# Pruned semaphore waits, with one wait of each instruction carried inside it

**Profile.** How to read it: one execution, slowest core, us unless ns; L and a number is a source line. 1 busy time by engine, 2 the same in 40 slices (tenths; PEclk the granted TensorE clock), 3 DMA queues, 4 the chain that set the end, 5 groups by cost and what they waited for, 6 DMA issues and landing times.

```text
span 4368.1 us, 77411 instructions; the slowest of 8 cores (4341.6 to 4368.1 us)
## 1 busy us (share of the span) xinstructions
PE 3689.4 (84%) x24348; PEld 1964.0 (45%) x24348; DVE 2203.3 (50%) x3788; ACT 1973.4 (45%) x3990; POOL 1181.5 (27%) x1098
## 2 busy tenths in 40 slices
PE   4888788888888888699797979289997799999998
PEld 3444444444444444455454545134443344444443
DVE  5466766666666666556767577422222222222212
ACT  5777777777777777333333323012221122221311
POOL 1344544454444444232232323121111000000000
PEclk9999999999999898799898989599998899999999
DMA  6100200020001000211111110473223935454441
GB/s 172 13 6 6 25 6 6 6 25 6 7 11 21 6 7 6 31 17 10 18 16 18 14 17 2 73 115 107 85 75 107 168 77 126 78 131 82 112 72 68
DMA packets 211018, 212.99 MB, mean 49 GB/s; under 512 B 107520, under 2 KB 181760, under 8 KB 210560
## 3 DMA queue, kind: packets, MB, share of 16 engines
q0 software_dynamic: 155072, 79.31, 14.7%
q1 hardware_dynamic: 55552, 128.73, 9.0%
HBM read 241.17 MB, written 46.14 MB: 66 GB/s over the span
## 4 chain that ended last, share of the span: by engine, by line
PE 66%; issue 10%; DVE 9%; ACT 6%; DMA 6%; POOL 2%; DVEq 0%; ACTq 0%; POOLq 0%; SPq 0%
PE psf L336 65%; DVE arena L363 7%; ACT arena L344 5%; DMA arena<-w_gate_up 3%; POOL arena L363 2%; DVE arena L374 1%; ACT arena L350 1%; PE psf L340 1%; DMA arena<-w_in 1%; DMA arena<-w_proj_b 1%; DMA obT_d<-arena 0%; DMA arena<-x 0%; DVE arena L352 0%; DVEq L253 0%; DVE arena L368 0%
## 5 line engine op out<-in xcount | busy, mean ns | idle before, releaser
L336 PE MATMUL psf<-arena 128*128 128x512 bf16 (+3 forms) x22126 | 3528.0, 313 | 512.7 <-DVE arena L363 250.5
L336 PEld LDWEIGHTS psf<-arena 128*128 128x128 bf16 x22126 | 1814.7, 104 | 2119.1 <-issue 912.5
L363 DVE TENSOR_TENSOR arena<-psf,arena 128x512 bf16<-128x512 f32 (+3 forms) x1584 | 1057.3, 684 | 1651.6 <-PE psf L336 1035.6
L363 POOL TENSOR_TENSOR arena<-arena 128x512 f32<-128x512 f32 (+3 forms) x769 | 899.9, 1180 | 1896.5 <-DVE arena L363 1314.8
L344 ACT ACTIVATE arena<-psf 128x512 f32<-128x512 f32 (+2 forms) x1266 | 642.5, 537 | 1185.4 <-PE psf L336 1089.6
L350 ACT CAST arena<-psf 128x512 bf16<-128x512 f32 (+1 forms) x1440 | 719.0, 552 | 589.9 <-PE psf L336 507.0
L344 ACT ACTIVATE arena<-arena 128x512 f32<-128x512 f32 (+1 forms) x807 | 530.6, 722 | 257.1 <-DVE arena L363 235.0
L363 DVE TENSOR_TENSOR arena<-arena,psf 128x512 f32<-128x512 f32 (+2 forms) x640 | 367.8, 599 | 153.0 <-ACT arena L344 103.9
L363 DVE TENSOR_TENSOR arena<-arena 128x256 bf16<-128x256 bf16 (+4 forms) x547 | 278.7, 531 | 142.4 <-ACT arena L344 119.7
L384 POOL DMA_DIRECT2D arena<-w_gate_up x48 | 42.0, 878 | 864.4 <-PE psf L336 836.8
L336 PE MATMUL psf<-arena,ones_b 128*128 128x128 bf16 (+1 forms) x940 | 208.6, 274 | 70.4 <-DVE arena L363 58.9
(11 more groups left out here) (26 smaller groups left out, 284.2 us busy)
## 6 DMA issues: line engine op xcount, KB each, us to landing
arena<-w_gate_up POOLq DMA_DIRECT2D x40, 1024.0 KB, 13.5
arena<-x SPq DMA_DIRECT2D x64, 512.0 KB, 4.8
arena<-x_d SPq DMA_DIRECT2D x64, 512.0 KB, 4.3
arena<-w_in POOLq DMA_DIRECT2D x84, 256.0 KB, 6.7
x_d<-arena SPq DMA_DIRECT2D x32, 512.0 KB, 2.9
out<-arena SPq DMA_DIRECT2D x32, 512.0 KB, 2.7
oaT_d<-arena SPq DMA_DIRECT2D x64, 128.0 KB, 1.8
arena<-oaT_d SPq DMA_DIRECT2D x8, 1024.0 KB, 6.9
```

The lines of the kernel that those rows point to most:

```text
L336: P.emit("pe", lambda e: e.matmul(out, lhsT=lhsT, rhs=rhs, start=start, stop=stop), reads=reads, excl=excl, cost=c)
L363: P.emit(eng, lambda e: e.tensor_tensor(out=out, in0=in0, in1=in1, op=op), reads=reads, writes=writes, excl=excl, cost=_vc(eng, out))
```

**Timings so far.**

| what | value |
|---|---|
| time, median of 3 runs | 4373.95 us |
| the profiled execution | 4369.6 us, with a span of 4368.1 us |
| busy, share of the span | TensorE 84%, VectorE 50%, ScalarE 45%, GpSimd 27% |
| chain that ended last, by engine | TensorE 66%, issue 10%, VectorE 9%, ScalarE 6%, DMA 6% |
| 1000 to 1500 us (delta rule) | TensorE busy 407.93 us, ScalarE 379.66, VectorE 336.68; granted clock 0.94 |
| 2300 to 2700 us (attention) | TensorE busy 337.01 us, VectorE 280.75, ScalarE 130.30; granted clock 0.94 |
| 3600 to 4000 us (FFN) | TensorE busy 390.91 us of 400; granted clock 1.00 |

**Task.**

```python
h = rms_norm(x, norm1_w[i])
proj = h @ w_in[i]                       # 10768 columns, split into the parts below
dq, dk, dv, dz, db, da, aq, ak, av, ga, gb = jnp.split(proj, splits, axis=-1)
qkv = jax.nn.silu(causal_depthwise_conv(jnp.concatenate([dq, dk, dv], axis=-1), conv_w[i]))
...
o_a = gated_delta_rule(q, k, v, g, beta)             # chunked, 8 heads x 128
o_a = rms_norm(o_a, dn_norm_w[i]) * jax.nn.silu(dz)
y_a = o_a @ w_proj_a[i]
...
o_g, lse_g = dilated_window_attention(...)           # 3 groups (window, dilation) x 4 heads
o_b = jnp.sum(alpha[..., None] * jnp.stack(outs), axis=0)
y_b = o_b @ w_proj_b[i]
x = x + (jax.nn.sigmoid(ga) * y_a + jax.nn.sigmoid(gb) * y_b) @ w_out[i]
h2 = rms_norm(x, norm2_w[i])
gate, up = jnp.split(h2 @ w_gate_up[i], 2, axis=-1)
x = x + (jax.nn.silu(gate) * up) @ w_down[i]
return rms_norm(x, final_norm_w)
```

**Modification.**

`finalize` now walks all instructions in their recorded order and keeps, for each engine, what values of all semaphores it already knows to be reached. A wait also teaches the engine what the awaited instruction's engine knew when that instruction was issued, so a wait that follows from another is dropped. The candidates are taken by falling scheduled end (`fin`). Of the waits kept, the one with the latest scheduled end is attached to the instruction itself; the others stay `wait_ge` instructions, in reversed order ahead of it. Transfers (`ins.dma`) carry none, since `EMBED_DMA` is False. The order of the work on each queue and the increments are the same.

```diff
+EMBED_DMA = False
...
@@ -240,25 +243,51 @@
         fin = [d for d in dlast if d is not None]
         lists = self.lists
         nwaits = {e: 0 for e in self.ENGS}
+        known = {e: {} for e in self.ENGS}
+        vc = {}
+        for ins in self.order:
+            kn = known[ins.eng]
+            cand = {}
+            for d in ins.deps:
+                key = id(d.sem)
+                if kn.get(key, 0) < d.val and (key not in cand or cand[key].val < d.val):
+                    cand[key] = d
+            wl = sorted(cand.values(), key=lambda d: -getattr(d, "fin", 0.0))
+            kept = []
+            for d in wl:
+                key = id(d.sem)
+                if kn.get(key, 0) >= d.val:
+                    continue
+                kept.append((d.sem, d.val))
+                kn[key] = d.val
+                for k2, v2 in vc[id(d)].items():
+                    if kn.get(k2, 0) < v2:
+                        kn[k2] = v2
+            ins.waits = kept
+            if ins.sem is not None:
+                snap = dict(kn)
+                snap[id(ins.sem)] = ins.val
+                vc[id(ins)] = snap
+        self.known_final = known
 
         def run(engname, eng):
-            seen = {}
             for ins in lists[engname]:
-                need_ = {}
-                for d in ins.deps:
-                    key = id(d.sem)
-                    if seen.get(key, 0) < d.val and (key not in need_ or need_[key][1] < d.val):
-                        need_[key] = (d.sem, d.val)
-                for key, (sm_, vl_) in need_.items():
+                wl_ = list(ins.waits)
+                emb = None
+                if wl_ and (EMBED_DMA or not ins.dma):
+                    emb = wl_.pop(0)
+                for (sm_, vl_) in reversed(wl_):
                     eng.wait_ge(sm_, vl_)
-                    seen[key] = vl_
                     nwaits[engname] += 1
                 r = ins.fn(eng)
+                if emb is not None:
+                    r._wait_ge(emb[0], emb[1])
                 if ins.sem is not None:
                     r.then_inc(ins.sem, 16 if ins.dma else 1)
             if engname == "sp":
+                kn = known["sp"]
                 for d in fin:
-                    if seen.get(id(d.sem), 0) < d.val:
+                    if kn.get(id(d.sem), 0) < d.val:
                         eng.wait_ge(d.sem, d.val)
 
         with nc.Block() as block:
```

More of the change, by code:

```diff
@@ L24 @@
     __slots__ = ("eng", "fn", "deps", "odeps", "dma", "need", "sem", "val", "cost", "seg", "idx",
-                 "prio", "nrem", "succ", "fin")
+                 "prio", "nrem", "succ", "fin", "waits")
     def __init__(self, eng, fn, dma):
```

**Estimate beforehand.** No engine is full in the delta rule, whose chain hops between engines with issue between; TensorE fills the FFN. Gains of 80 us (delta rule), 20 (attention) and 5 (last two stages), together about 105, gave 4270 us, between 4150 and 4360.

**Outcome.** The edit saved 0.99% of the run time.

The kernel took 4327.98 us in the median, against 4373.95 us before; the ratio is 0.9901, with a 95% interval of 0.9874 to 0.9927. The change makes the kernel 1.0% faster, 43 us by the ratio (46 by the two medians), where 104 us were forecast.

What follows compares the result with a forecast made beforehand.

Steps and rivals of the forecast that it cites:

- The mechanism and its direction: Between engines: a separate wait standing between release and work is worth about 0.06 to 0.11 us; waits satisfied earlier give nothing.
- The attention stage: Attention: TensorE carries 86% of the chain in a like stretch, issue 2.4%; perhaps 20 us of its 800 gained.
- The last two stages: The two stages at the end of the kernel: a gain of 5 us.
- The delta rule: Delta-rule stage: 9% of roughly 1750 us, or 160 us, counted half for TensorE's order and other chains: 80 us.
- the count: Delta-rule stretch of 30 us: some 35 pieces of issue, each losing 0.08 us, so 2.8 us or 9%.
- The strongest way to the other side: Matmuls on TensorE: a carried wait holds the weight load, 0.1 us on about 1500 releases, costing 150 us, giving 4420 us.
- the likeliest case: Whole kernel: faster by over 2%, chance 0.59, against 0.36 for within 2% and 0.05 for slower.

**Why the prediction was right or wrong.**

The main cause of the 1.0%: a wait that rides inside an instruction shortens the hand-over from one engine to the next (from the end of the awaited instruction to the start of the waiting one), where the waiting engine had been idle. From TensorE to VectorE it fell from 175 to 38 ns, from VectorE to TensorE from 146 to 57, and from VectorE to GpSimd, where several separate waits had stood in a row, from 206 to 80. With the embedding alone, nothing pruned, the kernel took 0.988 of the time before (0.982 to 0.995); with the pruning alone, nothing embedded, the delta rule lost 5 us and the attention 7 of their 1737 and 986. The Trainium skill (Perfetto Trace Analysis, section DVE / Act Engine Instruction) draws an instruction's own wait in a queue behind the sequencer, which is by then free to decode the next one; the hand-overs into these two engines agree (from TensorE to VectorE 175 to 38 ns, to ScalarE 97 to 37).

**The mechanism and its direction were right.** Separate waits between a release and the work cost time, and those that end early cost next to none: in the kernel before, only 11 starts of the delta rule came late although all that they waited for had ended over 0.15 us before, 1.5 us in sum on core 5. The prediction put a wait in a hand-over at 0.06 to 0.11 us, from the chain. In the kernel with every wait issued twice one more such wait cost 0.055 us on ScalarE, 0.069 on VectorE and 0.107 on TensorE. A wait for the engine's own last instruction is a hand-over too: on VectorE the next one started 104 ns behind it with a separate wait, 35 ns with a carried one, and 173 ns with the separate wait doubled; where the awaited work had ended over 0.3 us before, it started 80 ns ahead of the last record's end, with separate and with carried waits (records of one engine overlap a little). The Trainium skill (VectorE: DVE Perf Modes, section The DRAIN you can't avoid) says that a semaphore after each of eight copies cost nothing extra; these runs agree for the waits that had ended early, and differ for those on VectorE's own last instruction (104 and 35 ns).

**The attention stage came out.** Of the 104 us forecast (4270 us in all) 20 were its share. Measured: 24 (986 to 962 us). The 20 is in part luck: no step of the sum led to it, and the 2.4% of issue beside it was that of one stretch of 30 us, where the chain of core 5 has 15% in 890 us of the stage, nearly all under instructions that were executing (115 of 135 us, so 20 us were open). Its time at 1.2 GHz hardly changed (173 us before, 165 after), so the clock gave nothing back here. **The last two stages** were given 5 us and lost some 12, in a spread of some 10 us between cores.

**The delta rule was wrong**: 160 us by the sum, halved to 80 for TensorE's order and the other chains, and 14 us measured (1737 to 1723). Two things were missed.

First, the count. The prediction counted some 35 pieces of issue in 30 us of the chain and took each for a hand-over that could lose 0.08 us. Most of them were no hand-overs: in that very stretch, 8.6 of the 9.1 us of issue lie where the engine about to start was still executing. (The full chain there has 63 pieces of issue, 18 of them 0.2 to 0.35 us long; 35 is what a list of its longest pieces shows.) The chain from 1001 to 1005 us in the kernel before (start us, us, what) shows what the count was made of:

```profile
1001.36 0.02 ACTq L253
1001.38 0.35 issue
1001.73 0.67 ACT arena L344 x2
1002.39 0.30 issue
1002.70 0.19 ACT arena L350
1002.88 0.07 issue
1002.95 0.02 ACTq L253
1002.97 0.30 issue
1003.27 0.19 ACT arena L344
1003.46 0.33 issue
```

Beside it, ScalarE's own timeline of the same core and the same time (start us, us, engine, line, operation):

```profile
1000.77 1.08 ACT L350 CAST arena<-psf 128x512 bf16<-128x512 f32 x2 [0.59 <-PE psf L336]
1001.73 1.11 ACT L344 ACTIVATE arena<-psf 128x512 f32<-128x512 f32 x2
1002.70 0.20 ACT L350 CAST arena<-psf 128x3 bf16<-128x3 f32 x1
1002.74 1.20 ACT L344 ACTIVATE arena<-arena 128x512 f32<-128x512 f32 x2
1003.79 0.62 ACT L350 CAST arena<-psf 128x512 bf16<-128x512 f32 x1
```

ScalarE runs from 1000.77 without a gap. The wait at 1001.36 was over in its queue while the two casts that had begun at 1000.77 still ran, until 1001.85; the 0.35 us behind it are called issue because the chain steps from an instruction to the queue entry before it, and not to the one that the engine is executing. When the chain is laid over the engines' busy times, 171 of core 5's 210 us of issue in the delta rule lie where the engine about to start was still executing, and 115 of 135 in the attention. Some 40 us in the delta rule, and 20 in the attention, were open to the change on this chain at all, not 210 and 135. That also tells why issue could fall from 210 to 19 us on the chain and the stage by only 14.

Second, TensorE's clock. The kernel after spent 294 us of the delta rule at 1.2 GHz, the kernel before 217. That is 38 us more of full clock lost. Among cores that run the same kernel at a different clock the stage took 0.4 us more for each us of full clock lost (0.2 to 0.6 in single kernels), so the clock gave back an estimated 15 us. Taken to the clock of before in this way (stage time less 0.4 times the difference in full clock lost), the whole change is worth 29 us in the delta rule, the embedding without the pruning 26, the pruning with the carried waits of VectorE, ScalarE and GpSimd 21, with those of TensorE alone 14, and the pruning with none 6: the more is carried, the shorter the stage, and the 29 stay below the 40 us that were open. As measured the order is another: with TensorE alone carrying, the stage took 1713 us, and with TensorE carrying none 1707, both shorter than with the two together.

So the step that failed is the sum over pieces of issue in the delta rule: 80 us after halving, where some 29 were there, and 14 measured. The clock, which the sum did not have, then took about 15 of the 29. That most of the issue lay under running instructions is shown by the rows; the clock's share is an estimate from one slope and from medians, and was not tested by holding the clock.

**Why the clock was lower is open.** On core 5 of the kernel after, one fall to 1.2 GHz came at 1052.4 us and lasted 13.7 us; just before it TensorE had twice waited for VectorE, 1.45 and 1.56 us (start us, us, operation, in brackets the idle time before):

```profile
1046.14 0.62 PE L365 MATMUL psf<-arena 128*128 128x128 bf16 x8 [1.45 <-DVE arena L392]
...
1051.38 0.39 PE L365 MATMUL psf<-arena,ones_b 128*128 128x512 bf16 x1 [1.56 <-DVE arena L392]
```

There were about as many stretches at 1.2 GHz as before (34 to 37 against 37 to 42 on cores 5 to 7), but longer ones, although TensorE was idle for less of the stage (294 us against 336 on core 5). TensorE's carried waits alone are not the cause: with them alone the time at half clock came down to 167 us, and with those of the other engines alone to 171. Of these kernels only the one with both raised it, and why is not known; whether the gaps of the two interleaved streams fall otherwise was not looked at.

**The strongest way to the other side did not come.** A matmul's carried wait was to hold its weight load and cost 0.1 us on each release; the hand-over into TensorE fell by 89 ns instead. The weight load had stood behind the separate wait as well: after a release by VectorE it started 116 ns later before, and 53 ns later with the carried wait (core 5). The range, 4150 to 4360 us, held the time, but the likeliest case, faster by over 2%, did not come about.

**What to carry to other kernels.**

Let the instruction carry the wait that ends last, and leave early ones as they are: here nearly all that separate waits cost lay between a release and an idle engine. Before pieces of issue on a chain are summed, lay them over the timeline of the engine that they belong to, and count only those in which it was idle. When two parts of a change don't add up in a stage that TensorE shares, compare the granted clock before looking for a mechanism.

**What the runs showed of the hardware.**

- One more separate wait that an idle engine has to pass cost 0.055 us on ScalarE, 0.069 on VectorE and 0.107 on TensorE, where its own record shows 0.017, 0.021 and 0.051.
- A wait for the engine's own last instruction cost as well: on VectorE the next start came 104 ns behind it with a separate wait and 35 ns with a carried one, and 80 ns ahead of its end where the wait had ended early.
- Adding waits cost more than taking nearly as many away gave: the sum of the hand-overs in the delta rule fell by 147 us with the change (235 to 88) and rose by 155 with each wait issued twice (to 390), and the stage answered with 14 us less and 72 us more. TensorE had lost clock in both; at 0.4 us of stage for each us of full clock lost, an estimate, the two would be 29 less and 59 more.
- Less idle time of TensorE did not bring a higher clock: it spent 217 us of the delta rule at 1.2 GHz before, 294 with the whole change, 167 and 171 with either part of it, and 280 with each wait issued twice.
